# Attention projections of seven head pairs as 2x2 block products with seven multiplications

**Trace summary.** The page is one execution under the profiler, slowest core; times in us unless marked ns, Lnnn a source line. Parts: engine busy times, 40 slices in busy tenths (PEclk is TensorE's granted clock), DMA queues, the critical chain, the costliest instruction groups (busy, mean ns, idle before and its releaser), DMA issues. The chain is left out here.

```text
span 2519.0 us, 38259 instructions
## 1 busy us (share of the span) xinstructions
PE 2429.5 (96%) x14497; PEld 1577.8 (63%) x14498; DVE 1033.4 (41%) x2376; ACT 738.4 (29%) x1634; POOL 554.3 (22%) x505
## 2 busy tenths in 40 slices
PE   7999999998999999999899999999989999999998
PEld 4555555555555555555577877887654459477494
DVE  2454455417676675210655555665341110110100
ACT  3354445312122221011545544554221110010110
POOL 0211111013232232332443344442100100000000
PEclk8999999999999999999999999999989999999999
DMA  8224322312333334120210110112149998685931
GB/s 268 74 74 117 103 73 74 112 41 83 116 111 115 115 102 119 53 62 15 78 35 27 27 33 20 35 35 66 45 149 353 343 337 278 208 267 149 296 106 30
DMA packets 323354, 298.89 MB, mean 119 GB/s; under 512 B 5953, under 2 KB 285633, under 8 KB 323105
## 3 DMA queue, kind: packets, MB, share of 16 engines
q1 hardware_dynamic: 318880, 281.58, 36.7%
q0 software_dynamic: 4352, 15.60, 2.6%
HBM read 281.95 MB, written 13.63 MB: 117 GB/s over the span
## 5 line engine op out<-in xcount | busy, mean ns | idle before, releaser
L1394 PE MATMUL bank<-hidden,weight_ring 128*128 128x384 f32 x704 | 236.0, 489 | 5.4 <-ACT hidden L451 5.4
L688 PE MATMUL bank<-weight_ring,hidden 128*128 128x384 f32 x672 | 238.0, 498 | 1.6 <-ACT work L866 1.3
L1543 DVE SCALAR_TENSOR_TENSOR weight_ring<-weight_ring,silu_c 128x256 f32<-128x256 f32 x308 | 213.0, 732 | 5.5
L1394 PEld LDWEIGHTS bank<-hidden,weight_ring 128*128 128x128 f32 x704 | 132.8, 191 | 97.8 <-issue 11.0
L1394 PE MATMUL bank<-weight_ring 128*128 128x384 f32 x528 | 181.6, 494 | 0.3 <-DVE work L1551 0.3
L688 PEld LDWEIGHTS bank<-weight_ring,hidden 128*128 128x128 f32 x672 | 122.0, 191 | 92.6 <-issue 16.3
L1926 PE MATMUL bank<-work,weight_ring 128*128 128x224 f32 x768 | 147.7, 354 | 0.0
L2695 PE MATMUL bank<-work 64*64 64x64 f32 x3840 | 141.1, 222 | 5.1 <-DVE work L3482 2.3
L1926 PEld LDWEIGHTS bank<-work,weight_ring 128*128 128x128 f32 x768 | 144.1, 190 | 1.9 <-ACT work L2001 1.6
L1394 PEld LDWEIGHTS bank<-weight_ring 128*128 128x128 f32 x528 | 99.4, 192 | 70.0 <-issue 5.9
L2695 PEld LDWEIGHTS bank<-work 64*64 64x64 f32 x3840 | 128.6, 135 | 20.7 <-issue 12.6
(11 more groups left out here) (459 smaller groups left out, 4192.7 us busy)
## 6 DMA issues: line engine op xcount, KB each, us to landing
weight_ring<-in_moe_w_in SPq DMA_DIRECT2D x64, 1024.0 KB, 10.5
weight_ring<-in_ada_w SPq DMA_DIRECT2D x38, 1024.0 KB, 5.3
weight_ring<-in_ffn_w_in SPq DMA_DIRECT2D x44, 512.0 KB, 5.0
hidden<-in_moe_w_out SPq DMA_DIRECT2D x8, 2816.0 KB, 11.8
residual<-in_moe_w_out SPq DMA_DIRECT2D x8, 2816.0 KB, 16.4
work<-in_moe_w_in SPq DMA_DIRECT2D x16, 1024.0 KB, 10.7
weight_ring<-in_na_w_qkv SPq DMA_DIRECT2D x24, 512.0 KB, 9.6
weight_ring<-in_gdn_w_qkv SPq DMA_DIRECT2D x24, 512.0 KB, 4.1
```

The lines of the kernel that those rows point to most:

```text
L688: mm = nc.tensor.matmul(m.psum[6][:, 0:3 * P], m.H[:, k, t * P:(t + 1) * P], weights(u)[:, k, :], start=(k == 0), stop=(k == KD - 1))
L1394: mm = nc.tensor.matmul(bank[:, 0:HT], w[:, k, :], t[:, k, :], start=(first and k == 0), stop=(last and k == HK - 1), skip_group_check=True)
L1543: nc.vector.scalar_tensor_tensor(out=out, in0=ada_slab[:, k, :], scalar=by, in1=out, op0=ALU.mult, op1=ALU.add).then_inc(acc_ok, 1)
```

**Starting point.**

- median of 3 runs: 2516.91 us
- profiled execution, its own time: 2521.11 us
- span of the profile: 2519.0 us
- mean granted TensorE clock: 0.983 of full speed
- TensorE busy, whole span: 2429.5 us, 96%
- first pair's start, 82 to 98 us: TensorE busy 15.96 of 16.0 us, granted clock 0.85
- the seven pairs with a projection beside them, 98 to 449.4 us: TensorE busy 347.8 of 351.4 us, VectorE 176.6, ScalarE 169.3, GpSimd 52.1; DMA 80 GB/s
- last pair, 449.4 to 486 us: TensorE busy 36.35 of 36.6 us, VectorE 20.4, ScalarE 13.7; granted clock 1.00
- DMA in the last pair, 450.4 to 462 us: 287 to 387 GB/s in every slice of 1.3 us
- DVE copy of 128x256 out of PSUM: 415 ns
- ScalarE copies of 128x256 and 128x128 out of PSUM: 373 and 271 ns

**Reference program.**

```python
def _neighbourhood_attention(hl, hc, w_qkv, q_norm, k_norm, rpb, w_o):
...
    def heads(h):
        q, k, v = jnp.split(h @ w_qkv, 3, axis=-1)
        shp = h.shape[:2] + (NA_HEADS, NA_HEAD_DIM)
        return _rmsnorm(q.reshape(shp), q_norm) * scale, _rmsnorm(k.reshape(shp), k_norm), v.reshape(shp)

    q, k, v = heads(hl)
    qc, kc, vc = heads(hc)
    pc = jax.nn.softmax(jnp.einsum('bqhd,bkhd->bhqk', qc, kc).astype(F32), axis=-1).astype(vc.dtype)
    yc = jnp.einsum('bhqk,bkhd->bqhd', pc, vc).reshape(hc.shape) @ w_o
...
    o = lax.map(row_block, jnp.arange(R))
    yl = jnp.moveaxis(o, 0, 1).reshape(B, S, D) @ w_o
    return yl, yc
```

**Change tried.** Tokens are halved (3 tiles each), the width is halved (4 blocks of 128 each), and so are the 384 columns of a pair (192 each). Seven block products, each over half of the width and half of the columns, replace eight. GpSimd forms three sums of weight blocks and one in place for each pair; VectorE forms four sums of token blocks T1 to T4 once (each 128x1536), between the staging and the division of the first attention step. These sums take the place of the residual in SBUF, so the residual (128x6144 float32, 3 MB) is written to DRAM early in the kernel and read back at the start of the last pair, ahead of the first addition to it. The partial products are evicted and added by ScalarE and VectorE between the attention steps; the order of tiles in q and k, the PSUM bank of the context's output and the number of slabs of the other weights in flight (four, now two) change with it. The first pair is projected as before. In the scan of the gated DeltaNet two evictions are moved ahead of a convolution's tap on ScalarE.

The diff, cut to its core:

```diff
+    residual_kept, weights_ok, tokens_ok = slab_in[0], first_scale, qk_gain
...
-    HALVES = (((0,), (1,), (2,)), ((3,), (4,), (5,)), ((6,), (7,), ()), ((8,), (9,), ()), ((), (10,), ()), ((), (11,), ()))
+    UNITS = ("P1", "P2", "P6", "P5", "P7", "P3", "P4")
+    PLACES = ((2, 2, 1), (2, 2, 1), (2, 2, 0), (2, 1, 0), (0, 2, 0), (0, 2, 0))
+    AT_PLACE = [[sum(sum(p) for p in PLACES[:n]) + sum(PLACES[n][:k]) for k in range(4)] for n in range(6)]
+    assert AT_PLACE[5][3] == 3 * len(UNITS)
+    TILE_AT = (3, 0, 4, 1, 5, 2)
+    HK, HC, HT = KD // 2, 3 * P // 2, TOK // 2
+    T1, T2, T3, T4 = (m.xt[:, n * HK * HT:(n + 1) * HK * HT].rearrange("p (k t) -> p k t", k=HK) for n in range(4))
+    S1, S2, S4 = (m.ring[:, 3 * SLOT + n * HK * HC:3 * SLOT + (n + 1) * HK * HC].rearrange("p (k n) -> p k n", k=HK) for n in range(3))
+    p1, p5, u2 = (m.ring[:, 3 * SLOT + 3 * HK * HC + n * HC:3 * SLOT + 3 * HK * HC + (n + 1) * HC] for n in range(3))
+    X_BANK, Y_BANK = 6, 5
...
-    ada_steps = ring_steps(2 * ADA_SLABS, 4)
+    ada_steps = ring_steps(2 * ADA_SLABS, 2)
...
+            sp.wait_ge(slab_in[3], 16)
+            sp.dma_start(m.dram["residual_rows"].rearrange("p (k t) -> p k t", k=KD), m.X).then_inc(residual_kept, 16)
...
                 if not more:
+                    sp.dma_start(m.X, m.dram["residual_rows"].rearrange("p (k t) -> p k t", k=KD)).then_inc(residual_kept, 16)
...
+                w = weights(1 - u)
+                a11, a12, a21, a22 = w[:, 0:HK, 0:HC], w[:, HK:KD, 0:HC], w[:, 0:HK, HC:2 * HC], w[:, HK:KD, HC:2 * HC]
+                pool.wait_ge(w_in[1 - u], i * 48 + 48 * (1 + u))
+                pool.wait_ge(projected, pair * 21 + 6)
+                nc.gpsimd.tensor_tensor(S1, a21, a22, ALU.add).then_inc(weights_ok, 1)
+                pool.wait_ge(weights_ok, pair * 4 + 3)
+                nc.gpsimd.tensor_tensor(S2, S1, a11, ALU.subtract).then_inc(weights_ok, 1)
+                nc.gpsimd.tensor_tensor(a21, a11, a21, ALU.subtract).then_inc(weights_ok, 1)
+                pool.wait_ge(weights_ok, pair * 4 + 4)
+                nc.gpsimd.tensor_tensor(S4, a12, S2, ALU.subtract).then_inc(weights_ok, 1)
...
-            def half_tile(n, pair, u):
-
-                t = n // 2
-                if n % 2 == 0:
-                    pe.wait_ge(v_out, pair * 6 + t)
-                for k in range(4 * (n % 2), 4 * (n % 2) + 4):
-                    mm = nc.tensor.matmul(m.psum[6][:, 0:3 * P], m.H[:, k, t * P:(t + 1) * P], weights(u)[:, k, :],
-                                          start=(k == 0), stop=(k == KD - 1))
-                if n % 2:
-                    mm.then_inc(projected, 1)
+            def unit(n, i, pair, u):
+
+                t, name = n // 7, UNITS[n % 7]
+                w = weights(u)
+                lo, hi = slice(t * P, (t + 1) * P), slice(HT + t * P, HT + (t + 1) * P)
+                if name == "P1":
+                    if n == 0:
+                        pe.wait_ge(w_in[u], i * 48 + 48 * (2 - u))
+                        pe.wait_ge(raw_out, pair * 12 + 6)
+                    else:
+                        pe.wait_ge(raw_out, by_scalar(pair, t - 1, "c21"))
+                if name == "P2" and n > 1:
+                    pe.wait_ge(block_out, by_vector(pair, t - 1, "c12"))
+                if name == "P2" and n == 1:
+                    pe.wait_ge(block_out, pair * 9 + block_out_0)
+                if name == "P6":
+                    pe.wait_ge(weights_ok, pair * 4 + 4)
+                    pe.wait_ge(tokens_ok, 4)
+                    pe.wait_ge(raw_out, by_scalar(pair, t, "p1"))
+                if name == "P5":
+                    pe.wait_ge(block_out, by_vector(pair, t, "c11"))
+                if name == "P7":
+                    pe.wait_ge(weights_ok, pair * 4 + 5)
+                    pe.wait_ge(tokens_ok, 5)
+                    pe.wait_ge(raw_out, by_scalar(pair, t, "u2"))
+                if name == "P3":
+                    pe.wait_ge(weights_ok, pair * 4 + 6)
+                    pe.wait_ge(raw_out, by_scalar(pair, t, "p5"))
+                if name == "P4":
+                    pe.wait_ge(tokens_ok, 6)
+                    pe.wait_ge(block_out, by_vector(pair, t, "c22"))
+                tile = slice(t * P, (t + 1) * P)
+                first_cols, last_cols = slice(0, HC), slice(HC, 2 * HC)
+                bank, of, by, first_, last_ = {
+                    "P1": (X_BANK, m.H[:, 0:HK, lo], w[:, 0:HK, first_cols], True, False),
+                    "P2": (Y_BANK, m.H[:, HK:KD, lo], w[:, HK:KD, first_cols], True, True),
+                    "P6": (X_BANK, T2[:, :, tile], S2, False, False),
+                    "P5": (Y_BANK, T1[:, :, tile], S1, True, False),
+                    "P7": (X_BANK, T3[:, :, tile], w[:, 0:HK, last_cols], False, False),
+                    "P3": (Y_BANK, m.H[:, HK:KD, hi], S4, False, True),
+                    "P4": (X_BANK, T4[:, :, tile], w[:, HK:KD, last_cols], False, True)}[name]
+                for k in range(HK):
+                    mm = nc.tensor.matmul(m.psum[bank][:, 0:HC], of[:, k, :], by[:, k, :], start=(first_ and k == 0), stop=(last_ and k == HK - 1),
+                                          skip_group_check=True)
+                mm.then_inc(projected, 1)
...
-                            out = m.psum[4][hd, j * P:(j + 1) * P] if lat else m.psum[5][hd, (j - 4) * P:(j - 3) * P]
+                            out = m.psum[4][hd, j * P:(j + 1) * P] if lat else m.psum[4][hd, (j - 4) * P:(j - 3) * P]
...
+            def take_block(name, t, pair):
+                to, bank, after = {"p1": (p1, X_BANK, "P1"), "u2": (u2, X_BANK, "P6"), "p5": (p5, Y_BANK, "P5")}[name]
+                act.wait_ge(projected, unit_done(pair, t, after))
+                nc.scalar.copy(to, m.psum[bank][:, 0:HC]).then_inc(raw_out, 1)
+
+            def take_c21(t, pair, u):
+                act.wait_ge(projected, unit_done(pair, t, "P4"))
+                nc.scalar.copy(v[:, u, t, :], m.psum[X_BANK][:, P // 2:HC]).then_inc(v_out, 1)
+                nc.scalar.copy(raw(2 * t + 1)[:, HC:2 * P], m.psum[X_BANK][:, 0:P // 2]).then_inc(raw_out, 1)
...
-                        take_raw(1, pair + 1, 1 - u)
+                    if n == 0:
+                        evict(("p1", 0))
+                    if n == 2:
+                        evict(("p5", 1))
+                    if n == 3:
+                        evict(("p1", 2))
...
+            def token_sum(n):
+                h11, h12, h21, h22 = (m.H[:, k0:k0 + HK, t0:t0 + HT] for k0 in (0, HK) for t0 in (0, HT))
+                if n == 0:
+                    dve.wait_ge(residual_kept, 32)
+                    dve.wait_ge(hidden, 8)
+                    dve.wait_ge(hidden_scaled, 2 * KD + 8)
+                elif n != 2:
+                    dve.wait_ge(tokens_ok, 3 if n == 1 else 4)
+                to, a, b = ((T1, h12, h11), (T2, h22, T1), (T3, h22, h12), (T4, h21, T2))[n]
+                nc.vector.tensor_tensor(to, a, b, ALU.subtract).then_inc(tokens_ok, 1)
+
             for t in range(6):
                 sums(t, 0)
                 if t in (3, 5):
                     scale(t // 4, 0)
             stage(0, 0, 0)
+            for n in range(4):
+                token_sum(n)
             normalise(0, 0)
 
+            def c11(t, pair):
+                dve.wait_ge(projected, unit_done(pair, t, "P2"))
+                dve.wait_ge(raw_out, by_scalar(pair, t, "p1"))
+                nc.vector.tensor_tensor(raw(2 * t + 1)[:, 0:HC], p1, m.psum[Y_BANK][:, 0:HC], ALU.add).then_inc(block_out, 1)
+
+            def c22(t, pair, u):
+                dve.wait_ge(projected, unit_done(pair, t, "P7"))
+                dve.wait_ge(raw_out, by_scalar(pair, t, "p5"))
+                nc.vector.tensor_tensor(v[:, u, 3 + t, :], p5[:, P // 2:HC], m.psum[X_BANK][:, P // 2:HC], ALU.add).then_inc(v_out, 1)
+                nc.vector.tensor_tensor(raw(2 * t)[:, HC:2 * P], p5[:, 0:P // 2], m.psum[X_BANK][:, 0:P // 2], ALU.add).then_inc(block_out, 1)
+
+            def c12(t, pair):
+                dve.wait_ge(projected, unit_done(pair, t, "P3"))
+                nc.vector.tensor_tensor(raw(2 * t)[:, 0:HC], u2, m.psum[Y_BANK][:, 0:HC], ALU.add).then_inc(block_out, 1)
+
...
             def add_begun(g):
+                if g == 0:
+                    dve.wait_ge(residual_kept, 48)
                 dve.wait_ge(product, g + 1)
...
+                    if n == FIRST_LAT:
+                        dve.wait_ge(weighted, pair * N + FIRST_LAT + N)
+                        nc.vector.tensor_copy(m.O[:, bass.ds(pair, 1), 0:CTX], m.psum[4][:, 0:CTX].unsqueeze(1)).then_inc(out_copied, 1)
+                    if more and n == 1:
+                        c22(0, pair, 1 - u)
                     if n + 1 < N or more:
                         stage(n + 1, pair, u)
+                    if more and n == 0:
+                        c11(0, pair)
                     if more and n == 1:
+                        c12(0, pair)
```

(123 more changed lines are left out.)

**Predicted.** TensorE was taken as the limit, busy 347.8 of 351.4 us in seven pairs. The terms -31 + 5 + 8 + 7 = -11 us gave 2506 us, with a range of 2491 to 2521 us.

**Effect.** Change in run time: +1.5%.

The kernel after the change takes 2555.97 us (median of 4 runs, 2550.41 to 2556.44) against 2517.3 us before (4 runs): a ratio of 1.0148, 95% interval 1.0133 to 1.0162. It is slower by 38.7 us. The profiled execution after is the fastest of its four (2550.41 us, span 2548.5 us), so its trace shows 29.5 us of the loss.

The account below looks back on a forecast made before the run.

Parts of the forecast that it names:

- 20 us given back: In the attention, three losses set against TensorE's saving: 5 us token sums, 8 us late residual, 7 us waits in pairs.
- TensorE's saving, forecast at 31 us: In the seven pairs, 147 groups of 192-column matmuls at 1.39 us replace 238.0 us of matmuls: some 31 us less work.
- Waits of 1 us a pair, 7 us: In each of seven pairs TensorE waits for ScalarE's and VectorE's evictions between dependent units: 1 us a pair, 7 us lost.
- the stated risk: Chain of unit, eviction, sum, next unit doesn't fit between attention steps; TensorE stands 5 us a pair: about 2534 us.
- The token sums at the start, 5 us: Four token sums ahead of VectorE's first division take 7 to 12 us, some 4 hidden: about 5 us lost.
- The residual read back late, 8 us: In the last pair the residual loads behind 3.5 MB, about 9 us more; VectorE holds the next staging: about 8 us lost.
- The moved scan evictions, counted as nothing: In the DeltaNet scan, two evictions moved ahead of a tap on ScalarE were taken to cost nothing.

**Why the prediction was wrong.**

The prediction was 2506 us, faster, from 31 us less work on TensorE and 20 us given back. The measured outcome is 2556 us, 38.7 us slower. The main cause is GpSimd's four sums of weight blocks for each pair, which the sum of the prediction did not have at all. They run while VectorE scales q and k and divides, and slow its operations: two scalings of 128x256 took 3.91 us beside them and 0.76 us in the same place with the sums left out, and the 48 scalings of the layer 767 ns each instead of 439; the 32 divisions of 128x256 took 629 ns each instead of 353. TensorE waited for the scaling 2.0 us in four of the seven pairs and 0.5 us in two. With these sums left out, and all else of the change in place, the attention from the second scores to the output projection took 412.6 us, against 434.5 us with them and 410.6 us before the change: 21.9 of the 23.9 us that this stretch had grown.

The kernel before had a sign of it. The prediction priced a token sum, an addition of 128x1536 on VectorE, at 1.7 us with nothing beside it and at 4.9 us "in another place", and did not ask what made the difference. In the trace before, that second one (574.78 us, 4.87 us long) ran beside an addition of 128x1536 on GpSimd (573.03 us, 5.01 us long).

The Trainium skill, "SBUF — State Buffer", section "Who interferes with whom", says that VectorE and GpSimd share one pair of ports by an exclusive lock. The trace agrees in kind: each of the two scalings ended within 0.4 us behind the end of one of GpSimd's sums (1.81 and 1.86 us long), while VectorE's copies out of PSUM kept their 414 ns.

- **TensorE's saving, forecast at 31 us: right in kind, too large.** The groups of eight matmuls were priced at 1.39 us, of which 0.07 us for each change of group came from no row. (The 2.80 us given for a group before is 2.83 us by its row, 238.0 us for 84 groups; the sum does not use it.) In the trace they took 219.7 us over 147 groups, 1.49 us each, so the block products took 18.3 us less than the 238.0 us of the matmuls before. Some 6 us of that time is a lower clock behind a stop: 16 matmuls took 5.10 and 4.85 us at the start and 4.45 us in the sixth of the seven pairs, instead of 2.77 to 2.87. From the first to the last of seven pairs TensorE's busy time fell by 20.6 us, and by 24.2 us with the sums left out.
- **Waits of 1 us a pair, 7 us: the step that failed.** TensorE stands 29.7 us in the seven pairs, 26.2 us or 3.7 us a pair more than before. It is not the chain of a block product and its eviction, for which the 7 us were allowed and which was also the stated risk: those waits are 6.0 us. 9.1 us are the transposes behind the slowed scaling. 13.4 us are waits for ScalarE in two places, 1.33 and 0.61 us a pair, that did not wait before. At the first, one block product (1.47 us) stands where a half tile (2.75 us) had covered ScalarE's square root and copies. Moving one block product from the second place to the first removed the wait of 1.33 us, made the other 1.91 instead of 0.61 us, and the kernel took 2562.07 us: the work to cover with is what the change took away.
- **The token sums at the start, 5 us: 7.2 us.** The start of pair 0 grew from 24.3 to 31.5 us. VectorE's four sums took 2.01 to 3.36 us each and 12.0 us together, the upper end of the 7 to 12 us that were stated (at 1.7 and 4.9 us each it would be 7 to 19), and TensorE stood 7.53 us. With GpSimd's weight sums left out each took 1.75 us, TensorE stood 1.6 us, and the start was back below its old length (23.5 against 24.3 us). It is the same cause once more.
- **The residual read back late, 8 us: right in kind, 11.0 us.** The last stretch grew from 31.6 to 42.6 us. VectorE waited 11.4 us for it and TensorE 8.85 us. Read back ahead of three weight loads, the last stretch fell by 6.0 us, and the kernel by 7.9 us to 2548.09 us. That a lower clock behind the wait adds to it (0.88 of full speed in this stretch, 1.00 before) was missed.
- **The moved scan evictions, counted as nothing: 9 to 10 us.** In the scan of the DeltaNet two evictions had been put ahead of a convolution's tap on ScalarE. With the old order put back in the kernel after, it took 2547.09 us, 8.9 us less; with the new order alone in the kernel before, 2529.07 us against 2518.96. The old order had cost TensorE 1.74 us a head, waiting for ScalarE's eviction behind the tap. With the tap last, VectorE, whose own next operations in order are the rest of that convolution, updates the scan's state later, and TensorE waits 2.9 us a head for that: 20.2 us instead of 12.2 us for seven heads. That VectorE is late by this chain is read from the order of its operations in the program; the time is measured.

By the trace: -20.6 us of work + 26.2 us of standing in the seven pairs, + 7.2 us at the start, + 11.0 us at the end make 23.9 us with rounding; the part ahead adds 0.3 us and the later part 5.3 us, 29.5 us in the span. The medians lie another 9 us apart: the traced execution before was 3.8 us slower than its median, that after 5.6 us faster than its own. Some 3 us of this may be the clock in the seven pairs. They took 363.4 us instead of 360.4 in the traces of two kernels with the same code there (the residual read earlier; the old order in the scan), with TensorE busy 333.8 us instead of 330.7: three of the four waits of 2.0 us behind the slowed scaling were followed by 16 matmuls of 4.0 to 4.5 us instead of 2.77, where the trace after has one. So an execution in which the clock falls more often loses more to the weight sums than the trace after shows. What the rest of the 9 us is stays open.

What stays open: whether the weight sums could stand where VectorE does nothing that they slow. With both the weight and the token sums left out, the residual read earlier and the old order in the scan, the attention stretch took 403.8 us, 6.8 us less than before. That is about what such a schedule could give with the block products where they stand, not a time that was reached.

**What to carry to other kernels.**

An idle engine is not free work: before giving GpSimd additions in SBUF, look at which VectorE operations will stand beside them and who waits for those; a busy share of 52 us in 351 said nothing of it. Where a matmul group covers another engine's latency, halving the group uncovers it, so a saving on the bounding engine must be checked place by place against what hid behind it. Moving an operation of one engine also moves everything that another engine has behind its use in program order; both orders want to be read before the move.

**What the runs showed of the hardware.**

A short stop of TensorE can cost more than its length. With one block product moved forward TensorE waited 1.83 to 1.91 us for ScalarE once in each of seven pairs. After one of these waits the same eight transposes took 1.97 us instead of 1.09, and the clock granted in the 12 us around it was 0.86, where stretches without such an effect have 1.00. Five of the seven waits were followed by slower matmuls in this way, two were not. In the kernel after the change the waits of 2.0 us behind the slowed scaling did it once in four (16 matmuls in 4.45 us instead of 2.77), in two other kernels with the same code there three times in four. Behind the long stop of the last pair (8.85 us) the clock of the stretch was 0.88 against 1.00 before. So a stop of the same length did it in one place and not in another, and what decides is not shown.

An addition in SBUF on VectorE can be slowed to the pace of one on GpSimd beside it. Additions of 128x1536 took 3.25 to 3.36 us beside GpSimd's sums of 128x768 and 1.75 us without them; GpSimd's sums took 2.8 to 3.3 us there and 1.8 to 2.0 us beside shorter operations. VectorE's copies out of PSUM (414 ns) and its reductions (676 ns) kept their time.
